# Forgetting attention: another order of TensorE's half products between the attention steps

## The edit

Only TensorE's order inside a head changes; its matmuls and the lists of the other engines stay. The fills stand in pairs, `scores(3)` comes before `weigh_values(0)` and `scores(6)` behind fill 9, and the last steps are ordered anew.

```diff
                 turn_probs(0)
+                scores(3)
+                weigh_values(0)
+                turn_probs(1)
                 fill(4)
-                weigh_values(0)
-                scores(3)
-                turn_probs(1)
                 fill(5)
+                weigh_values(1)
                 scores(4)
-                weigh_values(1)
                 turn_probs(2)
                 fill(6)
                 fill(7)
                 weigh_values(2)
                 scores(5)
                 turn_probs(3)
                 fill(8)
+                fill(9)
                 weigh_values(3)
                 turn_probs(4)
                 scores(6)
-                fill(9)
                 weigh_values(4)
                 scores(7)
-                for t in range(5, NT - 1):
-                    turn_probs(t)
-                    fill(t + 5)
-                    weigh_values(t)
+                turn_probs(5)
+                fill(10)
+                fill(11)
+                weigh_values(5)
+                turn_probs(6)
                 fill(12)
+                fill(13)
                 turn_probs(NT - 1)
-                fill(13)
+                weigh_values(6)
                 weigh_values(NT - 1)
```

## The computation

```python
proj = jnp.einsum("bsd,de->bse", h, w_in)
z_ssm, xbc, dt_raw, q, k, v, z_att, f_logit, g_logit = jnp.split(proj, offsets, axis=-1)
...
logits = jnp.einsum("bhqd,bhkd->bhqk", qi, k).astype(jnp.float32) * scale
logits = logits + fi[..., :, None] - f_cum[..., None, :]
logits = jnp.where(pi[:, None] >= kpos[None, :], logits, -jnp.inf)
probs = jax.nn.softmax(logits, axis=-1).astype(v.dtype)
return jnp.einsum("bhqk,bhkd->bhqd", probs, v)
...
return o * jax.nn.silu(z)
```

## Baseline

| what | value |
|---|---|
| median of three runs | 1849.74 us (1847.68 to 1850.2) |
| the profiled execution | 1848.98 us, span 1847.4 us |
| TensorE busy over the span | 1815.8 us (98%) |
| VectorE busy over the span | 1220.1 us (66%) |
| ScalarE busy over the span | 744.3 us (40%) |
| stretch 685 to 742 us, about one head | TensorE 57.00 of 57.00 us, VectorE 46.68, ScalarE 27.43, granted clock 1.00 |

### Profiler output for the unedited kernel

The page is one execution under the profiler, slowest core; times in us unless marked ns, Lnnn a source line. Parts: engine busy times, 40 slices in busy tenths (PEclk is TensorE's granted clock), DMA queues, the critical chain, the costliest instruction groups (busy, mean ns, idle before and its releaser), DMA issues.

```text
span 1847.4 us, 26726 instructions
## 1 busy us (share of the span) xinstructions
PE 1815.8 (98%) x9823; PEld 1495.0 (81%) x9823; DVE 1220.1 (66%) x1627; ACT 744.3 (40%) x1144; POOL 220.0 (12%) x350
## 2 busy tenths in 40 slices
PE   7999999999999999999999999999999999999998
PEld 5778888888888888888888888878777778888886
DVE  5586554565468888788887444478366667676876
ACT  4333545454224444545445342252144445332422
POOL 2000111010102222022220000022100002110100
PEclk8999999999999999999999999999999999999999
DMA  9723966444522211122113843433311111210412
GB/s 296 241 49 63 154 99 122 100 146 128 168 72 57 81 58 48 54 80 80 57 44 100 295 153 102 116 129 102 115 35 49 37 34 57 57 47 21 146 32 103
DMA packets 177551, 181.21 MB, mean 98 GB/s; under 512 B 12147, under 2 KB 152824, under 8 KB 176568
## 3 DMA queue, kind: packets, MB, share of 16 engines
q1 hardware_dynamic: 163528, 130.71, 22.8%
q0 software_dynamic: 13920, 49.37, 11.9%
q10 hardware_dynamic: 16, 0.00, 0.0%
HBM read 139.56 MB, written 40.50 MB: 97 GB/s over the span
## 4 chain that ended last, share of the span: by engine, by line
PE 75%; PEld 12%; DVE 4%; issue 4%; ACT 2%; DMA 1%; DVEq 1%; SPq 0%; POOLq 0%; PEldq 0%; ACTq 0%; POOL 0%
PE acc L292 23%; PE acc L1670 16%; PE acc L311 14%; PEld acc L311 8%; PE acc L1698 3%; PE acc L3244 3%; PE work L1680 3%; PEld acc L292 2%; PE work L1690 2%; PE work L2677 1%; PE acc L2686 1%; PE work L2666 1%; PE acc L3582 1%; PE acc L615 1%; PEld acc L1072 1%
## 5 line engine op out<-in xcount | busy, mean ns | idle before, releaser
L311 PE MATMUL acc<-ha_hi,w_hi 128*128 128x512 f32 x640 | 257.4, 402 | 1.9 <-DVE nxt L2547 1.1
L311 PE MATMUL acc<-ha_hi,w_lo 128*128 128x512 f32 x640 | 249.9, 390 | 0.0
L311 PE MATMUL acc<-ha_lo,w_hi 128*128 128x512 f32 x640 | 249.3, 390 | 0.0
L268 ACT ACTIVATE w_hi<-w_raw 128x1024 fp32r<-128x1024 f32 x93 | 98.1, 1055 | 205.5 <-PE acc L292 82.5
L272 DVE TENSOR_TENSOR w_lo<-w_raw,w_hi 128x1024 fp32r<-128x1024 f32 x95 | 116.5, 1226 | 94.8 <-ACT w_hi L268 92.7
L292 PE MATMUL acc<-ha_hi,w_hi 128*128 128x512 f32 x544 | 169.9, 393 | 3.0 <-DVE w_lo L272 1.7
L292 PE MATMUL acc<-ha_lo,w_hi 128*128 128x512 f32 x544 | 167.7, 390 | 0.0
L292 PE MATMUL acc<-ha_hi,w_lo 128*128 128x512 f32 x544 | 167.6, 389 | 0.0
L311 PEld LDWEIGHTS acc<-ha_hi,w_hi 128*128 128x128 f32 x640 | 120.2, 188 | 29.1 <-issue 5.0
L311 PEld LDWEIGHTS acc<-ha_hi,w_lo 128*128 128x128 f32 x640 | 120.1, 188 | 26.0
L311 PEld LDWEIGHTS acc<-ha_lo,w_hi 128*128 128x128 f32 x640 | 120.4, 188 | 22.7
(11 more groups left out here) (558 smaller groups left out, 3748.4 us busy)
## 6 DMA issues: line engine op xcount, KB each, us to landing
w_raw<-in_w_in SPq DMA_DIRECT2D x99, 512.0 KB, 4.0
ada_home<-in_w_ada SPq DMA_DIRECT2D x8, 1024.0 KB, 11.2
w_raw<-in_w_out SPq DMA_DIRECT2D x11, 512.0 KB, 4.1
x_tok<-in_x SPq DMA_DIRECT2D x8, 512.0 KB, 6.5
xt_scr<-xt SPq DMA_DIRECT2D x1, 4096.0 KB, 13.1
w_ada_g<-in_w_ada SPq DMA_DIRECT2D x8, 512.0 KB, 11.4
acs_even<-acs_scr POOLq DMA_DIRECT2D x4, 1024.0 KB, 16.2
acs_odd<-acs_scr POOLq DMA_DIRECT2D x4, 1024.0 KB, 16.3
```

Source lines behind the costliest of these rows:

```text
L268: act.activation(w_hi[:, n % 2, :, :], w_raw[:, n % 2, :, :], ACT.Copy).then_inc(hi_done, 1)
L311: mm = pe.matmul(acc[:, 0, half * HALF:(half + 1) * HALF], w[:, n % 2, k, :], x[:, k, half * HALF:(half + 1) * HALF], start=(k == 0 and i ...
```

## Timing with the edit

The edit cost 2.9% of the run time.

The changed kernel takes 1903.11 us (median of six runs, 1900.64 to 1903.77) against 1849.97 us before (six runs): 1.0292 times the time before, 95% interval 1.0281 to 1.0302. The work is the same to the instruction: 9,823 matmuls before and after.

The account below looks back on a forecast made before the run. The prediction took TensorE, without a gap in a head, to bound the stage. Waits of 4.6 us a head, times 8 is 37 us, less 2 saved, on 1849.97 us before gave 1885 us, range 1864 to 1906.

Parts of the forecast that it names:

- No gain from fewer changes between kinds of matmul: Going between plain fp32 work and split products, three such runs fewer per head: a saving under 2 us in all.
- Fill 12 waits 2.4 us a head: Fill 12, now directly behind turn 6, waits for the eviction of fill 10: TensorE idles about 2.4 us a head.
- Fills 7 and 9 wait about 0.6 and 0.6 to 0.9 us: Fill 9 directly follows fill 8, before fill 7's eviction: 0.6 to 0.9 us; fill 7, VectorE waiting for fill 4: 0.6.
- The head's end costs an estimated 1 us: Later sixth weighing holds ScalarE's and VectorE's work on the next head's first weights; fill 2 had 0.3 us spare: 1 us.

## Review

### Why the prediction was right, and where its terms were off

The main cause of the loss is that TensorE, which had no gap in a head before, now stops for five fills in every head (three in the first), 4.93 us in all; fill q is the half product q of the next head's projections. All five wait because the new order moved work of TensorE while ScalarE and VectorE kept their lists. The costliest of the five is the first fill of the last pair (fill 12). It was put directly behind the transposes of block 6, while the bank that it needs is emptied by ScalarE only behind the copies of those same transposes and the last exponential. TensorE stood still for 2.35 us there in each of the 8 heads. With ScalarE's eviction and VectorE's read of the fill after it moved ahead of those steps, and TensorE's order left as changed, the kernel took 1879.37 us instead of 1903.11: this one place is worth 23.7 of the 53.1 us, 2.61 us a head and the falls of the clock that came with it. Moving the eviction alone gave back only 9.0, since the second fill of the pair then waited 1.74 us for VectorE, whose read stood behind the same exponential.

The prediction said slower, 1885 us (1864 to 1906), from waits at the same five fills; the measured 1903.11 us lies near the upper end. What the forecast sized too small or left out (the head's end, the cost of starting again, the clock) all adds time, and the saving that it took off did not come; that the time still fell inside the range is owed in part to the range's width. Point by point:

- *No gain from fewer changes between kinds of matmul* held. The prediction allowed up to 2 us for three runs of plain fp32 work fewer per head (the order has two fewer, 11 instead of 13); none is seen. The five waits of a head add up to 4.93 us, and each costs about 0.26 more than its idle time: at fill 12, from the start of the seven transposes to the second product there are 3.61 us (749.10 to 752.71 in the trace), against 0.99 without the wait (743.64 to 744.63 in the kernel with ScalarE's and VectorE's two reads moved ahead), 2.62 in all for 2.35 idle; the same sum gives 0.23 to 0.28 at the other four. 4.93 + 5 x 0.26 = 6.23 of the 6.46 us that a head grew. The weight loads of the turns of v, at the head's beginning, wait another 0.20 us for VectorE's read of the last head's fill 12: nothing is left to be a saving.
- *Fill 12 waits 2.4 us a head* was right: 2.35 idle. The cost of starting again, 0.27 here and about as much at every other wait, was not in the sum.
- *Fills 7 and 9 wait about 0.6 and 0.6 to 0.9 us* was right: 0.66 and 0.56 idle. For fill 7 the reason was right too: VectorE stood idle for 2.24 us ahead of its read of fill 4, against 1.15 before, and its chain runs from there to the low part of fill 7's weights. With only the front of the new order (up to the scores of block 7, and the old order behind) the kernel took 1863.49 us, 14.3 more than before, 1.82 a head, as each wait costs more than its idle time. The first head alone also waits 1.70 us ahead of the weighing of block 0, for ScalarE's copies, which was not foreseen.
- *The head's end costs an estimated 1 us* was the term most mis-sized. With the whole new order and those two reads moved ahead a head takes 61.72 us, with only the front of the new order 59.69: the remaining tail costs 2.03 us. Fill 0 waits 1.03 us and fill 2 another 0.33. The path forecast, from the later weighing of block 6 over ScalarE and VectorE to the next head's first weights, is the one in the chain of waits: ScalarE's next work for the new head started 1.44 us before that head instead of 3.7. But of these 2.27 us ScalarE waits only 0.97 for that weighing; some 1.2 come from the last transposes, which stand nearer to the head's end now that fill 13 goes before them, and this was not in the forecast. This share is read from the trace; no run moved either by itself. The rows on which the estimate rested showed the 0.3 us to spare at fill 2, but not how late fill 0's weights would be.
- *A lower clock* was not in the sum at all. In 3 of the 8 heads of the changed kernel's trace the clock fell to half behind the wait of fill 12, about 1.5 us each time, 4.5 in all.

The parts of a head are 1.82 (front) + 2.03 (head's end) + 2.61 (fill 12) = 6.46 us. They are differences in a row, so their sum proves nothing; a kernel with the new order from the turn of block 5 on only is the test: its head should take 57.87 + 2.03 + 2.61 = 62.51 us, and took 62.50 at full clock. So the front neither hid nor fed the other two; whether those two act on each other was not tested, as no run has the wait of fill 12 without the later head's end. For the whole: seven heads at 6.46 are 45.2, the first grew by 5.3 without the clock, and the clock gives 4.5: 55.0, against a span that grew by 53.5. About 1 us comes back at the end of the attention, where TensorE had waited 1.21 us for a transfer before and waits 0.26 now.

### What to carry to other kernels

When one engine's list is reordered, go through the lists of the engines that empty its buffers too: a producer moved directly behind another step waits if the emptying of its buffer stands, in another engine's list, behind that same step. The time to spare at each wait is the start of the step less the end of what it waits for, read from the trace before, and work that is moved away from between them is taken out of it. Look for the second wait behind the first: moving one reader gave 0.51 us a head, moving both 2.61 (9.0 and 23.7 us in all, the clock included).

### What was not expected of the hardware

A pause of 2.35 us was followed by a fall of TensorE's clock in some heads and not in others. Windows of the changed kernel at one such head (stretch, us, busy us and instructions of TensorE's matmuls, its weight loads, VectorE, ScalarE and GpSimd, then the granted clock, the DMA share and GB/s):
```profile
814.00:816.00 2.00, 0.38 (x4) 0.14 (x2) 1.40 (x1) 1.91 (x4) 2.00 (x2) 1.00 0.00 0
816.00:816.70 0.70, 0.00 (x0) 0.00 (x0) 0.39 (x2) 0.69 (x3) 0.70 (x1) 0.88 0.06 4
816.70:818.00 1.30, 1.26 (x3) 1.07 (x4) 1.30 (x1) 0.00 (x0) 0.92 (x1) 0.50 0.78 196
818.00:820.00 2.00, 2.00 (x6) 1.51 (x6) 1.81 (x4) 0.00 (x0) 0.56 (x1) 0.52 1.17 320
820.00:822.00 2.00, 2.00 (x10) 1.61 (x9) 0.84 (x2) 0.00 (x0) 0.00 (x0) 1.00 1.03 332
```
The granted clock is 0.50, that is 1.2 GHz, right after the pause and 1.00, 2.4 GHz, from about 820 us on. The products in between stand 0.43 us apart instead of 0.23; the last pair of this head took 7.08 us to the next transposes (816.74 to 823.82) against 5.60 in a head at full clock (752.38 to 757.98). The Trainium skill (TensorE: Matmul & The Clock Gate, "What's actually happening") has these two levels, set by how busy the engine has been; the trace agrees as to the levels and as to a fall behind a pause. The same pause left the clock at 1.00 in five heads.

In the kernel with the new order from turn 5 on only, whose pause is 2.36 us, it fell in five heads of eight. Windows of that kernel behind the pause of two heads, one in which it fell and one in which it did not:
```profile
684.00:686.00 2.00, 2.00 (x6) 1.55 (x5) 1.59 (x3) 0.00 (x0) 0.00 (x0) 0.50 1.14 336
...
812.00:814.00 2.00, 2.00 (x11) 1.64 (x10) 1.82 (x3) 0.00 (x0) 0.00 (x0) 1.00 1.19 323
```
With the whole new order and ScalarE's eviction of fill 10 alone moved ahead, where the longest pause of a head is 1.76 us, it fell in one head; with VectorE's read of fill 11 moved as well, where fills 12 and 13 do not wait, in none, though the first head has a pause of 1.70 us. What decides it at a given head stays open.
